# Splitting the high and low rows of a product: gMLP input projection of a two-layer streaming encoder

## The chip, the cores and the metric

The kernel runs on 1 core of one Trainium2 chip. The metric is the device time of one execution in microseconds (us), as a median over runs.

## The reference

Two layers of an encoder, over 512 prompt rows and 64 sample rows of width 1024. Layer 0 is a pooling and sparse-attention mixer followed by a mixture of experts; layer 1 is a gMLP mixer followed by a mixture of experts. The part around the change is the head of the layer 1 mixer ("mixer 2"):

```python
def rmsnorm(x, g):
    y = xf * lax.rsqrt(jnp.mean(xf * xf, axis=-1, keepdims=True) + RMS_EPS)
    return (y * g.astype(jnp.float32)).astype(x.dtype)

def gmlp_mixer(h, w_in, ln_g, ln_b, ws, bs, w_out):
    z = jax.nn.gelu(jnp.einsum('btd,de->bte', h, w_in))
    u, v = z[..., :GM_HALF], z[..., GM_HALF:]
    v = layernorm(v, ln_g, ln_b)
    ...
    return jnp.einsum('btc,cd->btd', gated, w_out), v
```

## The kernel before

The 576 rows lie in five tiles (four of 128 rows, the last of 64); NT is 5. A product of the projection is made of three: a value is kept as a high part, rounded to fp32r, and a low part, the remainder. `split_product` runs, for each of the 8 slices c of the inner dimension, high rows by high weights, high rows by low weights, and low rows by high weights, so 24 matmuls of 512 columns. Rows are hTh (high), hTl (low) and hTf (unrounded copy, in the tile named ring); weights are `high[q - 7]` and `dwl[:, q % 2]`.

The weights come in blocks q of 512 columns. Blocks 7 and 8 are the half v of the projection; `gm_in(n)` for n = 0 to 4 runs the five row tiles by block 7, and for n = 5 to 9 by block 8. Blocks 9 and 10 follow (`u_in`), then 11 and 12 (the output projection), and then layer 1's experts.

The engines around it, in their own written order:

- VectorE (DVE): after layer 0's experts it makes the low part of block 7 (L1274), then `norm(2, ...)`: for each tile `combine` (two passes, L1264 and L1266, whose second adds to s_res), then four small instructions (L949 to L952) and the normed row (L967, adds to s_h). The combine of tile j+1 stands ahead of the norm of tile j. After that VectorE waits for `ws_turn` and for the gelus.
- ScalarE (ACT): `split(7)` copies the block to its high part in two halves (each adds to s_hi); then `norm(2)`: for each j the square and root of tile j+1 (L679, L682), then `hT_copy(2, j)`, which copies the turned tile first to hTh and then to hTf (L654, two copies each) and adds to s_ht. After that come the gelus of `gm_in`, with `split(8)` between gelu 0 and gelu 1, and `split(9)` between gelu 5 and gelu 6.
- GpSimd (POOL): `hT_low(j)` (L592) waits for s_ht and subtracts hTh from hTf; then `weights_low(q)` for q = 8 to 12 (L586), two halves each, which adds to s_lo.
- TensorE (PE): `norm_turn(2, 0)` and `norm_turn(2, 1)` (8 transposes each, L1331), then `gm_in(0)`, turn 2, `gm_in(1)`, turn 3, `gm_in(2)`, turn 4, `gm_in(3)`, `gm_in(4)`, then `ws_turn` (8 transposes of another weight), then `gm_in(5)` to `gm_in(9)`. `gm_in(n)` for n below 5 waits for hTl of its tile (s_hl), for n of 4 or more for gelu n-4 (s_gev) as the four banks are used in turn, and the first product of a block q waits in `dense_ready(q)` for the block's low part (s_lo).
- SyncE (SP) issues the loads: block 9 once the products of block 7 are done (s_dwf), block 10 once those of block 8 are.

The matmul order of `split_product` (L1355, L1356):

```python
for n, (left, right) in enumerate(((hi, high[q - 7]), (hi, dwl[:, q % 2]), (lo, high[q - 7]))):
    ins = pe.matmul(acc, left[:, c, cols], right[:, c, :],
```

Of the kernel before, what the change touches and what calls it, by code (L numbers as in the profile page):

```python
# [6 lines left out]
F32 = mybir.dt.float32  # L7
# [87 lines left out]
def build(nc, a, out):  # L95

    es = ExitStack()
    with es:
# [155 lines left out]
        s_cache, s_gain, s_wr = sem("cache_loaded"), sem("gain_loaded"), sem("router_loaded")  # L254
        s_dw, s_dwf = [sem(f"dense_loaded{b}") for b in range(2)], sem("dense_used")
        s_pwl, s_gml = sem("pool_w_loaded"), sem("gmlp_small_loaded")
        s_ssq, s_h, s_tp, s_ht = sem("squares"), sem("rows_normed"), sem("rows_turned"), sem("hT_written")
        s_eps = sem("eps_set")
        s_gx, s_rt4, s_rc4 = sem("last_rows_by_gain"), sem("last_rows_turned"), sem("last_rows_copied")
# [264 lines left out]
        def _(pool):  # L524
# [69 lines left out]
            for l in range(2):  # L594
                pool.wait_ge(s_tabc, l + 1)
                for b in range(2):
                    pool.wait_ge(s_hst[b], 16 * ((3 - b) * (l + 1)))
                pool.wait_ge(s_tp, (2 * NT - 1) * (l + 1))
                pool.wait_ge(s_rt4, 2 * (l + 1))
                gather(l, 0, 0, 0)  # L600
                gather(l, 1, 1, 1)

                def step(i, b):
                    gather(l, i + 2, b, 2 * i + 2, i + 1)
                    scatter(l, i, b, 2 * i + 3)

                with pool.Fori(0, PAIRS // 2 - 1) as r:
                    step(2 * r, 0)
                    step(2 * r + 1, 1)
                gather(l, PAIRS, 0, 2 * PAIRS - 2, PAIRS - 1, o_xg[l])  # L610
                scatter(l, PAIRS - 2, 0, 2 * PAIRS - 1)
                scatter(l, PAIRS - 1, 1, 2 * PAIRS)

                pool.wait_ge(s_ovf, l + 1)
                npairs = pool.value_load(ovf[0:1, NOV + 1:NOV + 2], min_val=0, max_val=NOV // 2)
                with pool.If(npairs > 0):
                    pool.tensor_tensor(cell[:, 2 * l + 1:2 * l + 2], cell[:, 4:5], cell[:, 5:6], ALU.add).then_inc(o_cry[l], 1)
                    pool.wait_ge(s_sc[l][0], 16 * PAIRS // 2)
                    pool.nop().then_inc(o_fr[l], 1)
                    with pool.Fori(0, npairs) as m:  # L620
                        pool.wait_ge(o_t[l], m + 1)
                        carry(o_cry[l], 2 * l + 1, 7 * m + 1)
                        pool.tensor_copy(gix[:, 0, :], tab[:, bass.ds(m + PAIRS + 1, 1), :].rearrange("p a v -> p (a v)")).then_inc(o_cry[l], 1)
                        carry(o_cry[l], 2 * l + 1, 7 * m + 3)
                        pool.indirect_dma_start(xg[:, 0, :], None, h_rows[l], bass.IndirectOffsetOnAxis(ap=gix[:, 0, 0:1], axis=0),
                                                bounds_check=T - 1, oob_is_err=False).then_inc(o_xg[l], 16)
                        pool.wait_ge(o_y[l], 2 * m + 2)
                        carry(o_cry[l], 2 * l + 1, 7 * m + 4)
                        pool.tensor_copy(six[:, 0, :], tab[:, bass.ds(m + PAIRS, 1), :].rearrange("p a v -> p (a v)")).then_inc(o_cry[l], 1)
                        carry(o_cry[l], 2 * l + 1, 7 * m + 6)  # L630
                        pool.indirect_dma_start(y_rows[l], bass.IndirectOffsetOnAxis(ap=six[:, 0, 1:2], axis=0), yb[:, 0, :], None,
                                                bounds_check=2 * T - 1, oob_is_err=False).then_inc(o_sc[l], 16)
                        pool.wait_ge(o_sc[l], 16 * m + 16)
                        pool.wait_ge(o_xg[l], 16 * m + 32)
                        carry(o_cry[l], 2 * l + 1, 7 * m + 7)
                        pool.nop().then_inc(o_fr[l], 1)
                with pool.Else():
                    pass
                for b in range(2):
                    pool.wait_ge(s_sc[l][b], 16 * PAIRS // 2)  # L640
                pool.wait_ge(o_xg[l], 16)
                pool.nop().then_inc(s_moe[l], 1)
                if l == 0:
                    for j in range(NT):
                        hT_low(j, s_ht, TURNS[2])
                    pool.wait_ge(s_lo, 2)
                    for q in range(8, 13):
                        weights_low(q)


# [1 line left out]
        def _(act):  # L652
# [3 lines left out]
            def split(q):  # L656
                act.wait_ge(s_dw[q % 2], 16 * (q // 2 + 1))
                if q == 8:
                    act.wait_ge(s_res, 15)
                elif q > 8:  # L660
                    act.wait_ge(s_dwf, q - 1)
                for k in range(2):
                    copy(high[q - 7][:, 4 * k:4 * k + 4, :], dw[:, q % 2, 4 * k:4 * k + 4, :]).then_inc(s_hi, 1)

            def turned(j, dsts, low=None, at=None):
                low = 2 * (j % 2) if low is None else low
                at = T0[j] if at is None else at
                for dst in dsts:
                    for k in range(2):
                        ins = copy(dst[:, 4 * k:4 * k + 4, at:at + ROWS[j]],  # L670
                                   ps[low + k][:, :].rearrange("p (c t) -> p c t", c=4)[:, :, 0:ROWS[j]])
                return ins
# [11 lines left out]
            def hT_copy(n, j, low=None):  # L684
                act.wait_ge(s_tp, TURNS[n] + j + 1)
                if n in (1, 3):
                    turned(j, (hTn,), low, 0).then_inc(s_ht, 1)
                else:
                    turned(j, (hTh, hTf) if n == 2 else (hT,), low).then_inc(s_ht, 1)

            def last_copy(l, hf):
                act.wait_ge(s_rt4, 2 * l + hf + 1)
# [2 lines left out]
            def norm(n):  # L695
                before = lambda j: [0, 10, 15, 25, 30][n] - NT + j + 1
                ahead = n % 2 == 0
                if ahead:
                    square(n, 0, before(0))
                for j in range(NT):  # L700
                    if n == 3 and j == NT - 1:
                        last_copy(1, 0)
                    if not ahead:
                        square(n, j, before(j))
                    elif j + 1 < NT:
                        square(n, j + 1, before(j + 1))
                    if n == 3 and j == NT - 1:
                        last_copy(1, 1)
                    elif n < 4:
                        hT_copy(n, j)  # L710
# [186 lines left out]

            for n in range(2 * NT):
                j = n % NT
                if j == 1:  # L900
                    split(8 + n // NT)
                act.wait_ge(s_gps, n + 1)
                act.activation(v[0:ROWS[j], j, (n // NT) * 512:(n // NT + 1) * 512], ps[4 + n % 4][0:ROWS[j], :],
                               ACT.Gelu_apprx_tanh).then_inc(s_gev, 1)
# [34 lines left out]
        def _(dve):  # L939
# [331 lines left out]
            for k in range(2):  # L1271
# [2 lines left out]
                dve.tensor_tensor(dwl[:, 1, 4 * k:4 * k + 4, :], part, high[0][:, 4 * k:4 * k + 4, :].bitcast(F32),  # L1274
                                  ALU.subtract).then_inc(s_lo, 1)
            norm(2, lambda j: combine(0, j))

            dve.wait_ge(s_wst, 1)
            for k in range(2):
# [49 lines left out]
        def _(pe):  # L1329
# [19 lines left out]
            def split_product(acc, q, j, hi, lo, ready=None):  # L1349

                cols = slice(T0[j], T0[j] + ROWS[j])
                for c in range(C):
                    if ready is not None:
                        pe.wait_ge(ready, c + 1)
                    for n, (left, right) in enumerate(((hi, high[q - 7]), (hi, dwl[:, q % 2]), (lo, high[q - 7]))):  # L1355
                        ins = pe.matmul(acc, left[:, c, cols], right[:, c, :],  # L1356
                                        start=(c == 0 and n == 0), stop=(c == C - 1 and n == 2))
                return ins

            def plain_steps(bank, q, j, w, left, signal, n):  # L1360
# [373 lines left out]
            def gm_in(n):  # L1734
                q, j = 7 + n // NT, n % NT
                r = ROWS[j]
                if j == 0:
                    dense_ready(q)
                if n >= 4:
                    pe.wait_ge(s_gev, n - 3)  # L1740
                if n < NT:
                    pe.wait_ge(s_hl, j + 1)
                split_product(ps[4 + n % 4][0:r, :], q, j, hTh, hTl).then_inc(s_gps, 1)
                if j == NT - 1:
                    pe.wait_ge(s_gps, n + 1)
                    pe.nop().then_inc(s_dwf, 1)
# [26 lines left out]

            for n in range(2 * NT):
                gm_in(n)
                if n + 2 < NT:
                    norm_turn(2, n + 2)
                elif n == NT - 1:
                    ws_turn()
            u_in(0)  # L1780
            for n in range(C):
# [31 lines left out]
```

## Time and profile before

| what | value |
|---|---|
| median of 3 runs | 1124.54 us (1124.34 to 1125.65) |
| span of the profiled execution | 1124.2 us |
| TensorE busy | 925.5 us, 82% of the span |
| VectorE, ScalarE, GpSimd busy | 362.1, 274.2, 184.5 us |
| mean granted TensorE clock | 0.917 |

The profiled execution has no time of its own beside its span; the span is 0.3 us under the median of the runs. A start time in a row is in us from the start of the span. PE is TensorE's matmuls and PEld its weight loads, DVE is VectorE, ACT ScalarE, POOL GpSimd, and SPq is SyncE's queue of DMA issues. Matmuls are pipelined, so a matmul's row (0.39 us) overlaps the next; the pace is the distance of two starts.

### The profile page before, as it was taken

To read this page: it belongs to the slowest core of one execution; us is meant where nothing else is said; L and a number is where in the kernel's file an instruction comes from. 1 tells how busy PE (TensorE), PEld (TensorE's weight loads), DVE (VectorE), ACT (ScalarE), POOL (GpSimd) and SP (SyncE) were. 2 spreads that over 40 slices of the span, in tenths; PEclk is the share of its full clock that TensorE was granted. 3 is DMA by queue.
4 is the path that set the end of the run, shared out by engine and by line. 5 is a ranking of instruction groups with operands and counts; after the bars stand their busy time and mean duration, and the time that the engine had idled before them with its cause. 6 is when DMAs were issued, how large, how long until landed. Compare 5 with 4: busy or idle time off the path is not lost.

```text
span 1124.2 us, 12436 instructions
## 1 busy us (share of the span) xinstructions
PE 925.5 (82%) x4500; PEld 517.2 (46%) x4500; DVE 362.1 (32%) x906; ACT 274.2 (24%) x580; POOL 184.5 (16%) x260
## 2 busy tenths in 40 slices
PE   6999998999929997878855999999659988878750
PEld 4556554455523443333224779977524433323220
DVE  3048994443360111010029165323521110010017
ACT  4132224455412111011024333312211111111012
POOL 0000720000011221110102433330012220110110
PEclk9999998999969999889896999999769998989885
DMA  8210123500288999999966212054669999999926
GB/s 276 80 47 14 59 86 141 197 19 20 113 330 337 422 419 421 421 417 408 413 238 205 94 57 90 33 225 189 250 249 415 420 420 422 421 420 416 387 111 233
DMA packets 65786, 279.21 MB, mean 248 GB/s; under 512 B 14813, under 2 KB 21853, under 8 KB 39242
## 3 DMA queue, kind: packets, MB, share of 16 engines
q1 hardware_dynamic: 55946, 259.67, 58.6%
q0 software_dynamic: 9792, 18.90, 4.5%
q8 instruction: 31, 0.51, 0.2%
q14 instruction: 17, 0.14, 0.0%
HBM read 269.27 MB, written 26.03 MB: 263 GB/s over the span
## 4 chain that ended last, share of the span: by engine, by line
PE 57%; DMA 25%; DVE 6%; POOL 4%; ACT 4%; issue 2%; SPq 1%; POOLq 0%; ACTq 0%
DMA ring<-in_moe_w_up 22%; PE bank L1649 15%; PE bank L1367 12%; PE bank L1356 8%; PE bank L1331 5%; PE bank L1756 5%; PE bank L1662 4%; PE bank L1415 3%; PE bank L1479 1%; SPq L367 1%; PE bank L1547 1%; POOL mid L549 1%; PE bank L1514 1%; PE bank L1771 1%; DVE mid L967 1%
## 5 line engine op out<-in xcount | busy, mean ns | idle before, releaser
L1649 PE MATMUL bank<-ring,mid 128*64 128x512 f32 x928 | 236.5, 668 | 51.3 <-DMA ring<-in_moe_w_up 47.4
L1649 PEld LDWEIGHTS bank<-ring,mid 128*64 128x64 f32 x928 | 80.4, 153 | 204.1 <-issue 192.2
L654 ACT ACTIVATE mid<-bank 128x512 f32<-128x512 f32 (+6 forms) x182 | 84.7, 508 | 258.8 <-PE bank L1662 124.1
L1331 PE MATMUL bank<-con,mid 128*128 128x128 f32 (+2 forms) x614 | 96.5, 297 | 46.9 <-DVE mid L967 30.9
L1331 PEld LDWEIGHTS bank<-con,mid 128*128 128x128 f32 (+2 forms) x614 | 78.9, 180 | 93.3 <-issue 49.3
L1662 PE MATMUL bank<-ring,mid 128*64 128x512 f32 x464 | 106.0, 597 | 17.5 <-issue 13.1
L1233 DVE TENSOR_TENSOR mid<-mid,bank 128x256 f32<-128x256 f32 x32 | 13.5, 421 | 306.9 <-ACT mid L860 306.9
L1367 PE MATMUL bank<-dw,hT 128*128 128x402 f32 (+1 forms) x384 | 106.7, 462 | 0.6 <-PE bank L1367 0.6
L860 ACT ACTIVATE mid<-bank 128x256 f32<-128x256 f32 x32 | 12.3, 385 | 282.1 <-PE bank L1649 282.1
L1367 PEld LDWEIGHTS bank<-dw,hT 128*128 128x128 f32 (+1 forms) x384 | 58.2, 178 | 42.1 <-issue 8.7
L1367 PE MATMUL bank<-dw,ring 128*128 128x512 f32 (+1 forms) x192 | 69.5, 533 | 0.3 <-PE bank L1367 0.3
L1662 PEld LDWEIGHTS bank<-ring,mid 128*64 128x64 f32 x464 | 36.5, 136 | 67.0 <-issue 67.0
L565 POOL COPY six<-tab 128x2 int32 (+1 forms) x32 | 5.7, 178 | 369.2 <-DVE mid L1241 369.2
L1241 DVE COPY mid<-bank 128x512 f32<-128x512 f32 x32 | 22.1, 691 | 122.8 <-PE bank L1662 122.8
L586 POOL TENSOR_TENSOR dw_low<-dw,dw_high 128x2048 fp32r<-128x2048 f32 x10 | 47.9, 4812 | 72.5 <-ACT dw_high L654 72.5
L654 ACT ACTIVATE ring<-bank 128x128 f32<-128x128 f32 (+5 forms) x76 | 30.5, 425 | 102.1 <-PE bank L1367 63.4
L565 POOL COPY gix<-tab 128x2 int32 (+1 forms) x34 | 7.5, 220 | 259.6 <-DVE tab L1210 252.8
L679 ACT ACTIVATE mid<-x 128x1024 bf16<-128x1024 f32 (+1 forms) x25 | 26.4, 1055 | 60.4 <-DVE x L1266 28.9
L572 POOL DMA_INDIRECT mid<-h_rows,gix x34 | 35.9, 1056 | 17.9 <-issue 17.9
L1367 PEld LDWEIGHTS bank<-dw,ring 128*128 128x128 f32 (+1 forms) x192 | 26.6, 172 | 25.4 <-issue 21.2
L579 POOL DMA_INDIRECT y_rows<-mid,six x32 | 32.3, 1009 | 17.4 <-issue 17.4
L1356 PE MATMUL bank<-dw_high,hT_high 128*128 128x512 f32 (+1 forms) x80 | 32.4, 405 | 2.1 <-POOL dw_low L586 1.8
(209 smaller groups left out, 1194.5 us busy)
## 6 DMA issues: line engine op xcount, KB each, us to landing
ring<-in_moe_w_gate SPq DMA_DIRECT2D x58, 1024.0 KB, 12.0
ring<-in_moe_w_up SPq DMA_DIRECT2D x58, 1024.0 KB, 17.2
ring<-in_moe_w_down SPq DMA_DIRECT2D x58, 1024.0 KB, 18.9
hT<-in_moe_w_down SPq DMA_DIRECT2D x8, 1024.0 KB, 17.6
dw<-in_moe_w_gate SPq DMA_DIRECT2D x8, 1024.0 KB, 13.9
dw<-in_moe_w_up SPq DMA_DIRECT2D x8, 1024.0 KB, 16.3
dw<-in_gm_w_in SPq DMA_DIRECT2D x4, 2048.0 KB, 19.2
ring<-y_rows SPq DMA_DIRECT2D x8, 1024.0 KB, 7.9
```

Of the source, the lines that this page charges most:

```text
L572: pool.indirect_dma_start(xg[:, b, :], None, h_rows[l], bass.IndirectOffsetOnAxis(ap=gix[:, b, 0:1], axis=0), bounds_check=T - 1, oob_is_e ...
L579: pool.indirect_dma_start(y_rows[l], bass.IndirectOffsetOnAxis(ap=six[:, b, 1:2], axis=0), yb[:, b, :], None, bounds_check=2 * T - 1, oob_ ...
L586: pool.tensor_tensor(dwl[:, q % 2, 4 * k:4 * k + 4, :], part, high[q - 7][:, 4 * k:4 * k + 4, :].bitcast(F32), ALU.subtract).then_inc(s_lo, 1)
L654: return act.activation(dst, src, ACT.Copy, scale=scale)
L679: act.activation(junk[0:ROWS[j], :], x[0:ROWS[j], j, :], ACT.Square, scale=D ** -0.5, accum_out=st[0:ROWS[j], j:j + 1]).then_inc(s_ssq, 1)
L1331: return pe.transpose(dst, src, ident[0:k, 0:k])
L1356: ins = pe.matmul(acc, left[:, c, cols], right[:, c, :], start=(c == 0 and n == 0), stop=(c == C - 1 and n == 2))
L1367: ins = pe.matmul(acc, left(c), cols, start=(c == 0), stop=(c == C - 1))
L1415: ins = pe.matmul(unit_bank(n)[:, 0:HALF], dw[:, 0, c, g * P:(g + 1) * P], hT[:, c, (m % 2) * HALF:(m % 2 + 1) * HALF], start=(c == 0), st ...
L1649: ins = pe.matmul(ps[2 + b][64 * k:64 * k + 64, :].rearrange("p (w n) -> p w n", w=2), xT[:, b, c, 64 * k:64 * k + 64], w[:, k, :, c, :], ...
L1662: ins = pe.matmul(ps[6 + hf][64 * k:64 * k + 64, :], hhT[:, b, c, 64 * k:64 * k + 64], w[:, k, c, hf * 512:hf * 512 + 512], start=(c == 0) ...
L1756: ins = pe.matmul(ps[u_bank(n) + k][:, 0:HALF], w[:, c, cols], rows[:, c, k * HALF:(k + 1) * HALF], start=(c == 0 and i == 0), stop=(c == ...
```

## The change

- ScalarE signals each tile's high rows on their own semaphore, s_hth, and then copies hTf and signals s_ht as before.
- The products of block 7 use a new function: for all 8 slices first high rows by high and by low weights (16 matmuls, after s_hth), then the wait for the low rows (s_hl), then low rows by high weights (8 matmuls). The turns of tiles 2, 3 and 4 move inside the products of tiles 1, 2 and 3, after the first 8 matmuls of each.
- `split(8)` on ScalarE moves from behind gelu 0 into `norm(2)`, behind the square of tile 4 and ahead of the copies of tile 3.
- The low part of block 8 moves from GpSimd to VectorE, behind the norm of the last tile. GpSimd waits for it (s_lo at 4) and goes on with blocks 9 to 12.

```diff
@@ gpsimd
-                    pool.wait_ge(s_lo, 2)
-                    for q in range(8, 13):
+                    pool.wait_ge(s_lo, 4)
+                    for q in range(9, 13):
                         weights_low(q)
@@ scalar, hT_copy
                 if n in (1, 3):
                     turned(j, (hTn,), low, 0).then_inc(s_ht, 1)
+                elif n == 2:
+                    turned(j, (hTh,), low).then_inc(s_hth, 1)
+                    turned(j, (hTf,), low).then_inc(s_ht, 1)
                 else:
-                    turned(j, (hTh, hTf) if n == 2 else (hT,), low).then_inc(s_ht, 1)
+                    turned(j, (hT,), low).then_inc(s_ht, 1)
@@ scalar, norm
                     elif j + 1 < NT:
                         square(n, j + 1, before(j + 1))
+                        if n == 2 and j + 1 == NT - 1:
+                            split(8)
@@ scalar, gelus
             for n in range(2 * NT):
                 j = n % NT
-                if j == 1:
-                    split(8 + n // NT)
+                if n == NT + 1:
+                    split(9)
@@ vector
             norm(2, lambda j: combine(0, j))
+            for k in range(2):
+                dve.wait_ge(s_hi, 3 + k)
+                part = dw[:, 0, 4 * k:4 * k + 4, :]
+                dve.tensor_tensor(dwl[:, 0, 4 * k:4 * k + 4, :], part, high[1][:, 4 * k:4 * k + 4, :].bitcast(F32),
+                                  ALU.subtract).then_inc(s_lo, 1)
@@ tensor
+            def late_low_product(acc, q, j, hi, lo, between):
+
+                cols = slice(T0[j], T0[j] + ROWS[j])
+                pe.wait_ge(s_hth, j + 1)
+                for c in range(C):
+                    if c == C // 2:
+                        between()
+                    for n, right in enumerate((high[q - 7], dwl[:, q % 2])):
+                        pe.matmul(acc, hi[:, c, cols], right[:, c, :], start=(c == 0 and n == 0), stop=False)
+                pe.wait_ge(s_hl, j + 1)
+                for c in range(C):
+                    ins = pe.matmul(acc, lo[:, c, cols], high[q - 7][:, c, :], start=False, stop=(c == C - 1))
+                return ins
@@ tensor, gm_in
+                acc = ps[4 + n % 4][0:r, :]
                 if n < NT:
-                    pe.wait_ge(s_hl, j + 1)
-                split_product(ps[4 + n % 4][0:r, :], q, j, hTh, hTl).then_inc(s_gps, 1)
+                    late_low_product(acc, q, j, hTh, hTl, lambda: norm_turn(2, n + 1) if 1 <= n < NT - 1 else None).then_inc(s_gps, 1)
+                else:
+                    split_product(acc, q, j, hTh, hTl).then_inc(s_gps, 1)
@@ tensor, order
                 gm_in(n)
-                if n + 2 < NT:
-                    norm_turn(2, n + 2)
-                elif n == NT - 1:
+                if n == NT - 1:
                     ws_turn()
```

## Rows read from the trace of the kernel before

**Rows 1.** The chain that ended last, in order of time: start us, us, what
```profile
603.13 2.56 POOL hT_low L592
...
631.81 9.16 POOL dw_low L586 x2
...
668.94 13.03 PE bank L1756 x96
...
891.64 31.69 DMA ring<-in_moe_w_up
```
**Rows 2.** PE, instructions in order of time: start, us, line, [idle before <-releaser]
```profile
603.51 1.97 PE L1331 MATMUL bank<-con,mid 128*128 128x128 f32 x8 [2.57 <-DVE mid L967]
605.82 0.76 PE L1356 MATMUL bank<-dw_high,hT_high 128*128 128x512 f32 x1 [0.34 <-POOL hT_low L592]
606.38 0.63 PE L1356 MATMUL bank<-dw_low,hT_high 128*128 128x512 f32 x1
606.81 0.63 PE L1356 MATMUL bank<-dw_high,hT_low 128*128 128x512 f32 x1
...
612.80 1.04 PE L1331 MATMUL bank<-con,mid 128*128 128x128 f32 x8
613.60 0.48 PE L1356 MATMUL bank<-dw_high,hT_high 128*128 128x512 f32 x1
...
631.98 0.39 PE L1356 MATMUL bank<-dw_high,hT_low 128*128 128x512 f32 x1
632.21 0.40 PE L1356 MATMUL bank<-dw_high,hT_high 128*64 128x512 f32 x1
...
638.20 1.06 PE L1331 MATMUL bank<-con,ring 128*128 128x128 f32 x8 [0.30 <-PE bank L1356]
641.01 0.49 PE L1356 MATMUL bank<-dw_high,hT_high 128*128 128x512 f32 x1 [1.75 <-POOL dw_low L586]
```
**Rows 3.** Turns of tiles 0 and 1 on PE: ns min/median/max, first and last start
```profile
L1331 PE MATMUL bank<-con,mid x16: 421/421/478, 599.0 to 605.1; 128*128 128x128 f32 x16
```
**Rows 4.** Busy time by stretch; third from the right, PEclk, is the granted clock
```profile
605.60:608.50 2.90, 2.68 (x6) 2.15 (x7) 2.83 (x4) 2.38 (x5) 0.91 (x2) 0.50 0.54 63
608.50:612.80 4.30, 4.30 (x19) 3.52 (x18) 4.20 (x5) 1.05 (x3) 1.82 (x1) 0.95 0.00 0
```
**Rows 5.** ACT, instructions in order of time
```profile
616.98 0.29 ACT L682 ACTIVATE st<-st,eps 64x1 f32<-64x1 f32 x1
...
626.74 0.66 ACT L654 ACTIVATE hT_high<-bank 128x256 fp32r<-128x256 f32 x2 [4.43 <-PE bank L1331]
...
629.26 0.60 ACT L903 ACTIVATE mid<-bank 128x512 f32<-128x512 f32 x1
629.76 3.71 ACT L654 ACTIVATE dw_high<-dw 128x2048 fp32r<-128x2048 f32 x2
```
**Rows 6.** DVE, instructions in order of time
```profile
586.02 4.50 DVE L1274 TENSOR_TENSOR dw_low<-dw,dw_high 128x2048 fp32r<-128x2048 f32 x2 [3.56 <-ACT dw_high L654]
...
603.38 3.38 DVE L1264 SCALAR_TENSOR_TENSOR x<-ring,gates,x 128x1024 f32<-128x1024 f32 x1
...
619.35 1.28 DVE L967 SCALAR_TENSOR_TENSOR mid<-x,st,gain 64x1024 f32<-64x1024 f32 x1
```
**Rows 7.** POOL, instructions in order of time
```profile
622.38 2.39 POOL L592 TENSOR_TENSOR hT_low<-ring,hT_high 128x1024 fp32r<-128x1024 f32 x1 [3.50 <-ACT ring L654]
...
650.88 10.18 POOL L586 TENSOR_TENSOR dw_low<-dw,dw_high 128x2048 fp32r<-128x2048 f32 x2 [9.92 <-ACT dw_high L654]
```
**Rows 8.** SP's issues in order of time; last row: landing of the loads of dw, 540:660
```profile
552.40 17.20 SPq L350 DMA_DIRECT2D dw<-in_gm_w_in  x2
...
DMA to landing us min/median/max: 10.8/27.6/32.1
```
**Rows 9.** PE in layer 1's experts, instructions in order of time
```profile
828.53 9.87 PE L1649 MATMUL bank<-ring,mid 128*64 128x512 f32 x32 [1.33 <-ACT mid L654]
...
865.80 3.65 PE L1662 MATMUL bank<-hT,mid 128*64 128x512 f32 x16 [0.65 <-issue]
```

More of the change, by code:

```diff
@@ L256, in build @@
         s_pwl, s_gml = sem("pool_w_loaded"), sem("gmlp_small_loaded")
+        s_hth = sem("hT_high_written")
         s_ssq, s_h, s_tp, s_ht = sem("squares"), sem("rows_normed"), sem("rows_turned"), sem("hT_written")
```

## The prediction

> **What bounds the kernel now.** I read the chain that ended last first, and in it the stretch of the change, from the first normed row of mixer 2 to the first product of block 9. It goes from GpSimd's low rows of tile 0 (603.13) over TensorE's products to GpSimd's low weights of block 8 (631.81, 9.16 us), then to TensorE again, which reaches block 9 at 668.94 [rows 1]. Then I read TensorE instruction by instruction and looked for idle time, since only that can be won where it carries the chain [rows 2]. There are two idle places that the change touches: 0.34 us ahead of the first product, until the low rows of tile 0 are there, and 1.75 us ahead of the first product of block 8, until the low weights are there. Between them TensorE is busy without a break except for 0.30 us behind product 4. So the most that the change can win is bounded by these two places, about 2.5 us; the amount of matmuls is the same before and after.
>
> **Term 1: the wait for the low weights of block 8.** Before, ScalarE copies the block's high part behind gelu 0, from 629.76, and GpSimd subtracts from 631.81 to 640.97 [rows 1, 5]. TensorE turns the other weight at 638.20 and starts product 5 at 641.01 [rows 2]. Without the wait product 5 would follow the turns as product 1 follows those of tile 2: 612.80 to 613.60, 0.80 us for eight of the same shape [rows 2]. That puts it at 639.00, 2.01 us earlier. Is the low part ready? I follow the new order.
>
> ScalarE: turn 2 now stands inside product 1, behind 8 matmuls. The pace is 0.23 us (631.98 to 632.21) [rows 2], so it comes 1.84 us later. With the 0.24 us of term 2 it starts at 612.80 - 0.24 + 1.84 = 614.40 and ends at 615.44. Before, the root of tile 4 ended 617.27 - 613.84 = 3.43 us behind the end of turn 2 [rows 2, 5]; so now at 618.87. The copy of block 8 takes 3.71 us [rows 5] and ends at 622.6. It must have been loaded: it was issued by 552.40 + 17.20 = 569.6 and the slowest such load landed 32.1 us after its issue, so by 601.7 [rows 8].
>
> VectorE: the norm of tile 4 ended at 620.63, 3.36 us behind its root [rows 5, 6], so now at 622.2. Two halves of the low part took 4.50 us for block 7, against 9.16 us on GpSimd [rows 1, 6]: done at 626.8. TensorE needs it at 638.8. The cover is 12 us, which the next paragraphs may eat into without any cost; if it were all gone, the old wait of 2.0 us would be back. So term 1 is 2.01 us. Its lower bound is 1.75 us, the idle time itself; its upper bound is 2.01 us, since nothing else is taken out at this place.
>
> **Term 2: the start of product 0.** Turn 1 stays ahead of it in TensorE's queue, and that waits for VectorE (2.57 us idle before 603.51) [rows 2], so the earlier high rows of tile 0 can't start it at once. The turns of tile 1 start 0.22 us apart, the last at 605.1 [rows 2, 3], so a product without a wait can start at 605.3 instead of 605.82: 0.52 us. At this time the granted clock is 0.50, the level of 1.2 GHz, and goes to the other between 608.5 and 612.8, where its mean is 0.95 [rows 4]. Matmuls before it are 0.43 us apart (606.38 to 606.81), after it 0.23 us [rows 2]. If the clock rises at the same moment, 0.52 us at the slow pace do the work of 0.52 x 0.23 / 0.43 = 0.28 us: won is 0.24 us. If the rise comes along, all 0.52 us are won. Lower bound 0.16 us (only the 0.34 us of idle time, at the slow pace). I take 0.24 us, since the turns ahead of it, which stay where they are, also belong to the work before the rise.
>
> **Term 3: the new order in the products.** Same 24 matmuls, same turns of 0.80 us. Added are waits inside a product: one for the low rows in each of five, and the turn's two in each of three, 8 places. The nearest row is the border of products 3 and 4, where waits stood too: the starts are 0.23 us apart, the plain pace [rows 2]. So I cost them at nothing. The upper bound is the 0.30 us of a wait that follows the queue's own work [rows 2], 8 x 0.30 = 2.4 us. Ready in time? Product 2 starts one product and one turn (24 x 0.23 + 0.80 = 6.3 us) behind product 1, at 612.56 + 6.3 = 618.9, product 3 at 625.2, product 4 at 631.6.
>
> - ScalarE's copy of block 8 (3.71 us) now stands ahead of the copies of tile 3. These start at 622.6 and, at no more than twice tile 4's 0.66 us for two, high rows are there by 623.9 and both by 625.2 [rows 5]. Product 3 needs the high ones at 625.2, 1.3 us to spare.
> - GpSimd needs 2.39 us for the low rows of tile 3 [rows 7], so 627.6, and product 3 asks for them 16 matmuls and a turn in, 3.7 + 0.8 us, at 629.7. But VectorE's second half runs 624.5 to 626.8. A VectorE pass that took 3.38 us instead of 1.28 us began at 603.38, inside GpSimd's 603.13 to 605.68 [rows 1, 6]: one waits for the other. At worst GpSimd starts at 626.8 and is done at 629.2, still 0.5 us early.
> - Turn 4 starts at 625.2 + 1.8 = 627.0. From the copies of a turned tile 4 to the end of gelu 0 it was 629.86 - 626.74 = 3.12 us [rows 5], so gelu 0 ends at 628.1 + 3.1 = 631.2, and product 4 waits for it at 631.6. Only 0.4 us to spare; before it was 2.4 us. If this cover is gone it costs what is missing, and up to 1 us by a ScalarE that is as late as a second turned tile would make it.
>
> The Trainium skill (SBUF — State Buffer, "SBUF: two separate sides") calls the port that VectorE and GpSimd share "an exclusive lock, not a bandwidth split", held for a whole instruction. This speaks against giving VectorE a pass while GpSimd makes low rows; by it the sum is the same 0.5 us to spare at worst, and the stretched pass at 603.38 agrees with it. If VectorE were the one to wait, block 8 would be ready at 629 instead of 627, and is asked for at 639.
>
> **Behind it.** Block 9: ScalarE and GpSimd finish its low part at 661.06 [rows 7], and TensorE now asks at 668.94 - 2.25 = 666.7 [rows 1]; 5 us to spare, so the gain is passed on. Block 10's load, the gelus and the experts' loads of layer 1 all hang on TensorE's own progress. These experts end in waits for weights (31.69 us from 891.64) [rows 1], but the stream of loads is released by products that come earlier as well, so it moves as a whole.
>
> **Sum.** 2.01 + 0.24 + 0 = 2.25 us. The profiled span goes from 1124.2 to 1121.95 us; the runs' median lies 0.3 us above the span, so 1122.3 us. 0.2% of the time is 2.25 us, about what a measurement of this kernel can tell from no change, and my sum falls right on that line.
>
> **The rivals.**
>
> - *The waits inside the products cost (the other side).* If each of the 8 places empties TensorE, the gain is gone from 0.28 us each. For it: 0.65 us of idle time without a named releaser ahead of a matmul whose input was ready [rows 9]. At that price 8 x 0.65 - 2.25 = 2.95 us slower, 1127.5 us; slower by over 0.2% from 0.56 us each. Against: the 0.23 us at the border of products 3 and 4. 0.06.
> - *The change does nothing*: with 0.30 us at each place it is 1124.7 us, or the wait of 1.75 us turns up again at block 9. Against: 5 us to spare there. 0.09.
> - *A cover is gone*: gelu 0 or the low rows of tile 3 come up to 1 us late, 1123.3 us. For it: 0.4 and 0.5 us to spare. 0.13.
> - *More than the two places*: the rise of the clock comes along (another 0.28 us), and in layer 1 the first product of the experts, which took 9.87 us partly at the slow clock [rows 9] and releases a load, meets its rise sooner: half a microsecond more. 1121.5 us. For it: one execution of a stretch is one case of where the rise falls. 0.12.
> - *The forecast*, 1122.3 us, alone 1121.9 to 1122.7: 0.60.
>
> The Trainium skill (TensorE: Matmul & The Clock Gate, "Part 1: The HAM clock gate (the "warmup" mystery)") describes a clock that is granted by how busy TensorE has been; closing the 0.34 us gap can then only help, which would be the fourth case. The fall from 0.43 to 0.23 us between matmuls agrees that the clock follows the work here.
>
> **How the numbers follow.** The range leaves out the first rival and part of the second, and takes in the clock: 1121.3 to 1124.3 us. The forecast is cut by the 0.2% line: half of its 0.60 lies beyond. Faster: 0.30 + 0.12 = 0.42. Same: 0.30 + 0.13 + 0.09 = 0.52. Slower: 0.06.
>
> **What would show it.** In the profile of the changed kernel: VectorE's two passes onto dw_low right behind the last norm, near 622 to 627, and no wait of TensorE for GpSimd's dw_low; product 5 within 1 us of the turn of the other weight; product 0 starting within 0.1 us of the end of the turns of tile 1; turns 2 to 4 in the middle of products, later by 1.6 us, 1.6 us and 1.4 us; starts 0.23 us apart at the turn from high to low rows. Wrong would make it: idle time of TensorE at that turn, a wait for gelu 0 ahead of product 4, or a stretch from 603.5 to block 9 that is shorter by 2.2 us while the end of the program is not.

## The result and the profile after

The changed kernel took 1121.07 us (median of 12 runs, 1117.85 to 1124.72), the kernel before in the same comparison 1125.29 us (12 runs, 1122.13 to 1128.47). The ratio is 0.9964, with a 95% interval of 0.9948 to 0.9980, so 2.3 to 5.9 us faster. The medians are 4.2 us apart, where 2.25 us were forecast. The direction and the place were forecast; the time lies 0.23 us under the range, and 1.2 us under the forecast.

The span of the profiled execution is 1120.7 us, and that execution's time was 1122.54 us: 1.8 us lie around a span, and so they do in every later profile.

The chain that ended last in the changed kernel, from the last product of block 7 on (start us, us, what), answers to [rows 1]; GpSimd's low weights have left it:

```profile
638.01 1.86 PE bank L1382 x8
641.23 27.33 PE bank L1367 x120
668.87 13.03 PE bank L1783 x96
```

TensorE in the changed kernel, instructions in order of time, for [rows 2]. L1379 are the products with high rows, L1382 those with low rows, L1367 those of block 8:

```profile
605.63 1.97 PE L1342 MATMUL bank<-con,mid 128*128 128x128 f32 x8 [2.58 <-DVE mid L973]
607.25 0.77 PE L1379 MATMUL bank<-dw_high,hT_high 128*128 128x512 f32 x1
...
612.70 0.40 PE L1379 MATMUL bank<-dw_low,hT_high 128*128 128x512 f32 x1
612.93 0.85 PE L1382 MATMUL bank<-dw_high,hT_low 128*128 128x512 f32 x3
...
632.36 1.98 PE L1382 MATMUL bank<-dw_high,hT_low 128*128 128x512 f32 x8
634.17 0.40 PE L1379 MATMUL bank<-dw_high,hT_high 128*64 128x512 f32 x1
...
640.16 1.06 PE L1342 MATMUL bank<-con,ring 128*128 128x128 f32 x8 [0.30 <-PE bank L1382]
640.98 0.48 PE L1367 MATMUL bank<-dw_high,hT_high 128*128 128x512 f32 x1
```

Both idle places are gone. Product 5, the first of block 8, starts 0.82 us behind the turns of the other weight, where it was 2.81 us: 1.99 us won, against 2.01 forecast. The product of tile 0 starts 1.62 us behind the turns of tile 1, where it was 2.31 us: 0.69 us earlier, against 0.52 forecast. From high to low rows the starts are 0.23 us apart (612.70 to 612.93), the plain pace: the wait inside a product costs nothing.

The other engines of the changed kernel, for [rows 5 to 7], in order of time; ScalarE:

```profile
620.76 0.29 ACT L683 ACTIVATE st<-st,eps 64x1 f32<-64x1 f32 x1
620.96 3.70 ACT L655 ACTIVATE dw_high<-dw 128x2048 fp32r<-128x2048 f32 x2
624.57 1.05 ACT L655 ACTIVATE hT_high<-bank 128x512 fp32r<-128x512 f32 x2
...
633.04 2.07 ACT L909 ACTIVATE mid<-bank 128x512 f32<-128x512 f32 x4
```

VectorE:

```profile
622.68 1.28 DVE L973 SCALAR_TENSOR_TENSOR mid<-x,st,gain 64x1024 f32<-64x1024 f32 x1
623.88 4.48 DVE L1286 TENSOR_TENSOR dw_low<-dw,dw_high 128x2048 fp32r<-128x2048 f32 x2
```

GpSimd:

```profile
626.66 3.94 POOL L593 TENSOR_TENSOR hT_low<-ring,hT_high 128x1024 fp32r<-128x1024 f32 x1 [4.46 <-ACT ring L655]
631.81 1.29 POOL L593 TENSOR_TENSOR hT_low<-ring,hT_high 128x512 fp32r<-128x512 f32 x1 [1.21 <-ACT ring L655]
```

This execution reached the turns of tile 1 at 605.63 instead of 603.51, 2.1 us later, before anything that the change touches; so its times stand 2.1 us behind those of the kernel before. VectorE's low part ends at 628.36, 12.6 us ahead of product 5. GpSimd's low rows of tile 3 took 3.94 us instead of 2.39, since VectorE's second half ran until 628.36. They ended at 630.60, 1.8 us ahead of 632.36. Gelu 0, the first of the four in ScalarE's last row, ended at 633.6 and product 4 started at 634.17: 0.5 us to spare, against 0.4 forecast.

A single execution can also mislead. The two traces reach block 9 at nearly the same time (668.94 and 668.87), yet the changed kernel ends 3.5 us sooner. Of the chain behind it, in the kernel before:

```profile
799.16 2.85 PE bank L1479 x16
...
828.53 9.87 PE bank L1649 x32
```

The changed kernel:

```profile
799.10 1.98 PE bank L1504 x16
...
826.41 8.77 PE bank L1674 x32
```

The same 16 matmuls took 2.85 us in one and 1.98 us in the other, the first product of the experts 9.87 and 8.77 us. The granted clock of these stretches, in the third column from the right, is lower in the kernel before (busy time by stretch):

```profile
799.00:802.00 3.00, 2.84 (x17) 2.77 (x17) 0.66 (x4) 1.70 (x5) 0.00 (x0) 0.67 0.95 328
828.50:834.00 5.50, 5.47 (x14) 1.90 (x16) 0.00 (x0) 1.19 (x1) 0.90 (x1) 0.50 1.01 425
```

The changed kernel:

```profile
799.00:801.00 2.00, 1.90 (x16) 1.86 (x16) 0.27 (x2) 1.63 (x5) 0.00 (x0) 1.00 0.99 377
826.40:831.00 4.60, 4.59 (x14) 1.57 (x16) 0.00 (x0) 1.16 (x1) 0.88 (x1) 0.63 1.01 420
```

Whether that belongs to the change or to the execution is the question of the experiments.

### The profile page after: what moved, and what is told of

Read it like the earlier page. It is cut to its first block, busy times and chain, and to the rows that moved or that the text cites. A ratio compares the mean times of both kernels' runs of the same rounds, so it can differ in the third digit from the quotient of the medians.

```text
span 1120.7 us, 12436 instructions
## 1 busy us (share of the span) xinstructions
PE 921.8 (82%) x4500; PEld 514.2 (46%) x4500; DVE 367.9 (33%) x908; ACT 274.0 (24%) x580; POOL 176.5 (16%) x258
## 4 chain that ended last, share of the span: by engine, by line
PE 59%; DMA 24%; DVE 7%; ACT 3%; POOL 3%; issue 2%; SPq 1%; POOLq 0%; ACTq 0%
DMA ring<-in_moe_w_up 22%; PE bank L1674 15%; PE bank L1392 12%; PE bank L1367 7%; PE bank L1342 5%; PE bank L1783 5%; PE bank L1687 4%; PE bank L1440 3%; PE bank L1379 2%; SPq L368 1%; PE bank L1504 1%; PE bank L1572 1%; POOL mid L550 1%; DVE mid L973 1%; PE bank L1539 1%
## 5 line engine op out<-in xcount | busy, mean ns | idle before, releaser
L1239 DVE TENSOR_TENSOR mid<-mid,bank 128x256 f32<-128x256 f32 x32 | 13.5, 421 | 307.8 <-ACT mid L866 307.8
L587 POOL TENSOR_TENSOR dw_low<-dw,dw_high 128x2048 fp32r<-128x2048 f32 x8 | 38.7, 4864 | 77.4 <-ACT dw_high L655 77.4
L1084 DVE CUSTOM_DVE_ANT_0 mid<-bank,ring 128x128 f32<-128x128 f32 (+4 forms) x40 | 16.9, 459 | 51.9 <-PE bank L1539 51.9
```

The source lines that it names most:

```text
L587: pool.tensor_tensor(dwl[:, q % 2, 4 * k:4 * k + 4, :], part, high[q - 7][:, 4 * k:4 * k + 4, :].bitcast(F32), ALU.subtract).then_inc(s_lo, 1)
```

## The experiments

In all of them I read two durations from the starts on TensorE: the *stretch*, from the turns of tile 1 to the first product of block 9, and the *rest*, from there to the end of the span. The stretch holds all that the change touches.

### Both kernels again

Nothing edited.

> The changed kernel once more, nothing edited. In the first pair of profiles the stretch from the turns of tile 1 to the first product of block 9 shrank from 65.4 to 63.2 us, and the rest of the program, from block 9 to the end, from 455.3 to 451.8 us. Theory A (local): the change is worth the 2.2 us of its own stretch; the 3.5 us of the rest lie where the granted clock happened to fall and rise in that execution, and belong to no kernel. Then the stretch is again 63.2 us (within 0.7 us, by where the clock rises in product 0), the rest is anything from 450 to 457 us, and the ratio lies near 0.998. Theory B (systematic): moving the later stages 2 us ahead also moves them to a better place against the clock. Then the rest is again within 0.7 us of 451.8 us and the ratio is 0.9965 or less.

> The kernel before, nothing edited, as the measure of what timing a kernel against itself gives. Theory A: stretch 65.4 us within 0.7 us, rest anywhere from 450 to 457 us and so not reliably 455.3 us, ratio 1.000 within 0.0015. Theory B: rest again within 0.7 us of 455.3 us.

> The kernel before, one more look. In two profiles its idle 1.75 us ahead of product 5 was followed by block 8 in 27.9 us, at the full clock. Theory A: it is 27.9 us again, and the wait costs 2.0 us and no more. Theory C: in some executions the clock falls behind this wait as well, block 8 takes up to 29.5 us, and the change is worth more than its 2.2 us in those.

> The same as the look before it: 27.9 us for block 8 by theory A, up to 29.5 us by theory C in this or another of the looks. The rest of the program, from block 9 to the end, was 455.3 and 450.6 us in two looks; again anywhere from 450 to 457 us.

> The changed kernel for the third time. Its stretch from the turns of tile 1 to block 9 was 63.2 and 62.2 us, against 65.0 to 65.4 us in four profiles of the kernel before. If its mean is 2.2 us shorter, as predicted, this one is 63.1 us and the ratio of this call is near 0.998; if the product of tile 0 also gains by where the clock rises, 62.2 to 62.7 us and 0.9975.

> One more look at the changed kernel: the stretch is 62 to 63.3 us, block 8 takes 27.9 us, the clock rises 1.8 to 4.3 us behind the start of product 0, and the rest of the program is anywhere from 450 to 457 us.

> The same as the look before it: stretch 62 to 63.3 us, the rest of the program anywhere from 450 to 457 us.

| kernel | stretch, one value for each profile | mean | rest |
|---|---|---|---|
| before | 65.43, 65.33, 65.42, 65.00, 65.65, 64.90, 64.89 | 65.23 | 455.3, 450.6, 455.2, 454.6, 450.4, 450.8, 451.9 |
| changed | 63.24, 62.19, 63.09, 62.20, 63.23 | 62.79 | 451.8, 453.1, 451.9, 450.9, 452.0 |

(The last three values of before were taken later, below.)

The ratios: the changed kernel 0.9971 (0.9953 to 0.9990) and 0.9975 (0.9957 to 0.9993), the kernel before against itself 0.9996 (0.9976 to 1.0015). The stretch is 2.44 us shorter in the mean, about 0.5 us either way, and the two sets of values don't meet. The rest scatters by 4.9 us among profiles of one and the same kernel. In the second profile of the kernel before, the 16 matmuls took 1.98 us as in the changed kernel, and the first product of the experts 9.08 us; of its chain:

```profile
800.06 1.98 PE bank L1479 x16
...
827.48 9.08 PE bank L1649 x32
```

So the local theory holds for what the first pair of traces seemed to show: those 3.5 us are of the execution. The theory that the later stages are always better placed in the changed kernel falls; that they are so more often is not excluded. The 16 matmuls took 2.8 to 3.1 us in three of the seven profiles of the kernel before, those with the rests of 454.6 to 455.3 us, and 1.98 us in all five of the changed kernel. But the changed kernel with 18 transposes added (below) had them slow too:

```profile
798.15 3.31 PE bank L1504 x16
```

The kernel with turn 1 inside product 0 (below) took 3.52 us for them. So the slow case does not belong to the kernel before alone, and twelve profiles are too few to say how often each kernel meets it. The idle 1.75 us of the kernel before was followed by block 8 in 27.9 us in all seven profiles, so nothing here bears out theory C.

The stretch varies with the moment at which the clock rises in product 0; I take for it the start of the first matmul whose row is shorter than at the slow clock. In the changed kernel's first profile that was 4.0 us behind the product's start, in its fourth 1.9 us. The 2.1 us between them, at matmuls 0.43 instead of 0.23 us apart, make the 1.0 us between 63.24 and 62.20. The latter, busy time by stretch:

```profile
604.80:606.60 1.80, 1.80 (x6) 1.46 (x5) 1.76 (x2) 1.43 (x3) 0.53 (x1) 0.50 1.27 151
606.60:613.00 6.40, 6.40 (x29) 5.31 (x28) 6.23 (x8) 2.08 (x5) 2.67 (x1) 0.98 0.01 1
```

and TensorE's instructions in order of time, from the start of product 0:

```profile
604.79 0.78 PE L1379 MATMUL bank<-dw_high,hT_high 128*128 128x512 f32 x1
...
606.64 0.49 PE L1379 MATMUL bank<-dw_high,hT_high 128*128 128x512 f32 x1
606.97 0.39 PE L1379 MATMUL bank<-dw_low,hT_high 128*128 128x512 f32 x1
```

### Block 8 alone

From the kernel before, only what the change does for block 8; GpSimd's and the gelus' side of it, as in the change, is left out here:

```diff
...
+                        if n == 2 and j + 1 == NT - 1:
+                            split(8)
...
+            for k in range(2):
+                dve.wait_ge(s_hi, 3 + k)
+                part = dw[:, 0, 4 * k:4 * k + 4, :]
+                dve.tensor_tensor(dwl[:, 0, 4 * k:4 * k + 4, :], part, high[1][:, 4 * k:4 * k + 4, :].bitcast(F32),
+                                  ALU.subtract).then_inc(s_lo, 1)
```

> From the kernel before: only the second part of the change, block 8 copied inside the norm and its low part made by VectorE; the products keep the old order, with the low rows awaited ahead of each. If the two parts add up without touching each other, this alone gives term 1: the idle 1.75 us ahead of product 5 is gone and the stretch is 63.4 us. My theory: ScalarE's copy of block 8 now delays the copies of tile 3 to about 622.9, VectorE's second half is running by then, GpSimd's low rows of tile 3 come at 627.5 instead of 624.8 and product 3, which asks for them at 626.6, waits 1.0 us. Then the stretch is 64.4 us, with a wait of PE for hT_low of about 1 us, and the ratio near 0.999.

Ratio 0.9983 (0.9967 to 0.9999), stretch 64.12 us. Product 5 again follows the turns by 0.82 us, 1.99 us won; and product 3 now waits for the low rows of tile 3. TensorE in order of time:

```profile
628.56 1.09 PE L1338 MATMUL bank<-con,mid 64*128 64x64 f32 x8
630.19 0.50 PE L1363 MATMUL bank<-dw_high,hT_high 128*128 128x512 f32 x1 [0.53 <-POOL hT_low L592]
```

GpSimd:

```profile
625.84 4.29 POOL L592 TENSOR_TENSOR hT_low<-ring,hT_high 128x1024 fp32r<-128x1024 f32 x1 [4.11 <-ACT ring L654]
```

VectorE:

```profile
623.42 4.48 DVE L1282 TENSOR_TENSOR dw_low<-dw,dw_high 128x2048 fp32r<-128x2048 f32 x2
```

The wait ahead of product 3 is 0.53 us, against 1.0 us expected. Still the stretch is 1.1 us shorter than the mean of the kernel before, so this part alone keeps more than half of its 1.99 us. The mechanism is the one I expected: the low rows of tile 3 took 4.29 us while VectorE's pass ran. That is what the order by high and low rows is for once block 8 is moved: it asks for these rows 3.7 us and a turn later.

### The order alone

From the changed kernel, with `split(8)` behind gelu 0 and the low part of block 8 on GpSimd, as before (GpSimd's and VectorE's lines are left out here):

```diff
-                        if n == 2 and j + 1 == NT - 1:
-                            split(8)
...
-                if n == NT + 1:
-                    split(9)
+                if j == 1:
+                    split(8 + n // NT)
```

> From the changed kernel: only its first part, high rows ahead of low ones and the turns inside the products; block 8 is copied behind gelu 0 and its low part made by GpSimd, as before. If the order alone brings something, the stretch shrinks by 0.2 to 0.5 us. My theory: turn 4 comes 1.4 us later inside product 3, so gelu 0, the copy of block 8 and GpSimd's two halves all end 1.4 us later, near 642.4, and product 5 waits for them 3.5 us instead of 1.75 us. Then the stretch is 66.8 us and the ratio near 1.001.

Ratio 1.0023 (1.0005 to 1.0041), stretch 68.43 us, where 66.8 us was expected. Against the kernel before, the stretch is 3.2 us longer, and so is the time: 3.2 us by the means, 1.2 us either way. TensorE's wait is the 3.5 us that I expected, and the granted clock fell behind it. TensorE in order of time:

```profile
641.09 1.06 PE L1335 MATMUL bank<-con,ring 128*128 128x128 f32 x8 [0.30 <-PE bank L1375]
645.67 0.50 PE L1360 MATMUL bank<-dw_high,hT_high 128*128 128x512 f32 x1 [3.51 <-POOL dw_low L587]
...
646.27 0.63 PE L1360 MATMUL bank<-dw_high,hT_low 128*128 128x512 f32 x1
646.69 0.63 PE L1360 MATMUL bank<-dw_high,hT_high 128*128 128x512 f32 x1
```

Busy time by stretch, the clock again third from the right:

```profile
645.60:649.60 4.00, 3.93 (x10) 3.13 (x11) 0.00 (x0) 0.00 (x0) 0.01 (x1) 0.57 0.99 355
649.60:675.00 25.40, 25.28 (x111) 19.17 (x109) 11.61 (x16) 6.09 (x7) 11.10 (x2) 1.00 0.04 16
```

Matmuls 0.43 us apart from 646.3 to 649.3, and block 8 took 29.54 us instead of 27.9. Neither part does the change's whole work alone: one gives a wait to product 3, the other makes the wait ahead of product 5 longer.

### The same with the wait filled

```diff
                 ins.then_inc(s_wst, 1)
+                for g in range(31):
+                    turn(ps[3][:, (g % 4) * P:(g % 4 + 1) * P], ident, P)
```

> The kernel with only the order changed, and 31 transposes more behind the turns of the other weight, into a bank that nothing reads, so that TensorE works through its wait for the low weights. Without them the wait was 3.5 us and the products of block 8 took 29.5 us instead of 27.9 us, for the granted clock fell behind it. Theory A (an idle stretch costs its length and, from some length on, the clock behind it): block 8 takes 27.9 us again, the stretch from the turns of tile 1 to block 9 is 66.8 us instead of 68.4 us, and the time falls by about 1.6 us. Theory B (the fall had nothing to do with the idle stretch): block 8 takes 29.5 us again and the time stays.

Ratio 1.0000 (0.9984 to 1.0016), stretch 66.54 us, block 8 in 27.87 us. TensorE in order of time:

```profile
640.33 3.55 PE L1335 MATMUL bank<-con 128*128 128x128 f32 x31
644.04 0.51 PE L1360 MATMUL bank<-dw_high,hT_high 128*128 128x512 f32 x1 [0.16 <-POOL dw_low L587]
```

Busy time of a stretch behind it:

```profile
644.00:652.00 8.00, 7.96 (x35) 6.63 (x36) 1.47 (x3) 2.20 (x2) 0.00 (x0) 1.00 0.64 231
```

Product 5 starts as late as without the filling (4.61 against 4.58 us behind the turns), and the 1.7 us of the fallen clock are back. So the fall came from the idle stretch, as far as one profile with it and one without can show.

### Turn 1 inside product 0

```diff
             norm_turn(2, 0)
-            norm_turn(2, 1)
...
-                    if c == C // 2:
+                    if c == at:
...
+ ... lambda: norm_turn(2, n + 1) if n < NT - 1 else None, 2 if n == 0 else 4)
```

> From the changed kernel: turn 1 no longer stands ahead of product 0 but inside it, after its first 4 matmuls. In the changed kernel product 0 starts 6.2 us after the first turn of tile 0, since turn 1 waits for VectorE's row; the high rows of tile 0 are copied 3.1 us after that turn. Theory A (each microsecond of the stretch is a microsecond of the time): product 0 starts at 3.2 us, works at the slow clock, and the stretch from the turns of tile 0 to block 9 (69.9 us before, 67.8 and 66.7 us in two profiles of the changed kernel) falls to 64.5 to 66 us; ratio 0.995 to 0.9965. Theory B (the start does not matter, since the next turns wait for VectorE's rows): the turn of tile 2 waits inside product 1 and the stretch stays within 0.5 us of 67.2 us, ratio 0.997.

Ratio 0.9958 (0.9942 to 0.9974), the lowest of all, but not apart from the changed kernel's. Product 0 starts 3.24 us behind the first turns, as expected; TensorE in order of time:

```profile
600.82 1.97 PE L1342 MATMUL bank<-con,mid 128*128 128x128 f32 x8 [17.30 <-DVE mid L973]
604.06 0.77 PE L1379 MATMUL bank<-dw_high,hT_high 128*128 128x512 f32 x1 [1.27 <-ACT hT_high L655]
```

From the turns of tile 0 to block 9 it took 66.64 us, where the changed kernel took 67.34 us in the mean of five profiles (66.74 to 67.79). That is neither theory's number. No turn waits inside a product, as theory B wanted, and 0.7 us of the 2.9 us by which product 0 is earlier arrive. The clock rose 5.7 us behind the start of product 0, which is 8.9 us behind the turns of tile 0; in the changed kernel it rose 8.0 to 10.2 us behind them, 9.2 us in the mean. So the rise did not come earlier with the product. What the earlier start bought were the four matmuls ahead of turn 1, done at the slow pace: they save 4 x 0.23 = 0.9 us of later work as an estimate, less some for turn 1, which starts 0.5 us later. One profile can't say what it is in the mean.

### The won 2 us given back, and 12 us added

The 18 and the 108 transposes stand at the same place as the 31 above, in the changed kernel.

> The changed kernel with 18 transposes more behind the turns of the other weight, so that product 5 starts 2.0 us later, about as it did before, with TensorE at work in between. Theory A (the change is worth what its stretch is shorter by): 2.0 us of the gain are gone, the stretch from the turns of tile 1 to block 9 is 64.2 to 65.3 us, and the time is within 1 us of the kernel before, ratio 0.9985 to 1.000. Theory D (most of the measured gain comes from elsewhere, for instance the placement of later stages or another cost of the old order): the time stays 1.5 us or more below the kernel before, ratio 0.9985 or less.

> The changed kernel with 108 transposes more behind the turns of the other weight, into a bank that nothing reads: product 5 starts 12.0 us later, with TensorE at work in between. Theory A: a microsecond in this stretch is a microsecond of the time; against the three timings of the changed kernel (mean 1121.7 us) the time rises by 12.0 us, within 1.5 us, and the stretch from the turns of tile 1 to block 9 is 74 to 75.3 us. Theory E: the stages behind multiply it, as 2.5 us less in the stretch went with 3.3 us less in the time; then it rises by 15 us or more.

> A look at the kernel before, for the rest of the program from block 9 to the end: 455.3, 450.6, 455.2 and 454.6 us in four looks, against 451.8, 453.1, 451.9, 450.9 and 452.0 us in five looks at the changed kernel. Theory A: both kernels have the same rest, and further looks at the kernel before fall at 451 to 453 us as often as at 455 us. Theory E: it is 454.5 us or more again.

> As the look before it: theory A, the rest is 450 to 456 us with no preference; theory E, 454.5 us or more.

> As the look before it: theory A, the rest is 450 to 456 us with no preference; theory E, 454.5 us or more.

TensorE in order of time with 18 more, then with 108 more:

```profile
637.28 1.06 PE L1342 MATMUL bank<-con,ring 128*128 128x128 f32 x8 [0.30 <-PE bank L1382]
638.18 2.13 PE L1342 MATMUL bank<-con 128*128 128x128 f32 x18
640.07 0.48 PE L1367 MATMUL bank<-dw_high,hT_high 128*128 128x512 f32 x1
```

```profile
638.49 1.06 PE L1342 MATMUL bank<-con,ring 128*128 128x128 f32 x8 [0.30 <-PE bank L1382]
639.39 11.95 PE L1342 MATMUL bank<-con 128*128 128x128 f32 x108
651.10 0.47 PE L1367 MATMUL bank<-dw_high,hT_high 128*128 128x512 f32 x1
```

With 18 more product 5 starts 2.79 us behind the turns, as in the kernel before (2.81 us), and the ratio is 1.0001 (0.9983 to 1.0018), against 0.9975 of the changed kernel in the same comparison: by the means of 12 runs each, 2.8 us slower, 1.6 us either way, for 1.97 us in front of product 5. The gain is gone, so it is this place that carries most of it. Theory D's ratio of 0.9985 or less is met only at the lower edge of the interval. The stretch in the one profile was 64.18 us, as the clock rose early.

With 108 more the stretch is 74.80 us, 12.0 us over the changed kernel's mean, and the ratio 1.0102 (1.0086 to 1.0118). Against the three timings of the changed kernel, 36 runs with a mean of 1121.66 us, the mean of its 6 runs is 13.5 us higher, 0.9 us either way. That is at the edge of theory A's 12.0 within 1.5, and under theory E's 15. But set against the kernel before in the same comparison it is 11.4 us slower, 1.2 us either way, for a stretch that is 9.6 us longer; with the 3.2 us by which the changed kernel is faster over all timings, that makes 14.6 us, about 1.4 us either way. So theory E's multiple is not excluded by the times. The three further profiles of the kernel before had a rest of 450.4, 450.8 and 451.9 us, so theory E's 454.5 us falls: the mean of seven is 452.7 us, that of five profiles of the changed kernel 452.0 us.

## Why the prediction was wrong, point by point

- *Direction, place, and term 1: right.* 1.99 us in the traces against 2.01. The low weights of block 8 were ready 12.6 us early, against the 12 us of cover.
- *Term 2, the start of product 0: too small, in two ways.* The sum in it is off: if 0.52 us at the slow pace do the work of 0.28 us, then 0.28 us are won, and not 0.52 - 0.28 = 0.24 us (its lower bound, 0.16 us, has the same slip and would be 0.18 us). And the product starts 0.69 us earlier, not 0.52 us; the same rule then gives 0.69 x 0.23 / 0.43 = 0.37 us. From the turns of tile 1 to those of the other weight the mean of seven profiles is 34.52 us before, that of five 34.10 us after: 0.42 us. The fourth rival had the rise of the clock come along with the product. The profiles don't show that: behind the turns of tile 1, which stay where they were, it rose after 4.6 us in the mean before (3.3 to 5.9 us) and after 4.7 us in the changed kernel (3.5 to 5.6 us). At a scatter of over 2 us the means settle this only roughly.
- *Term 3, waits inside the products: right*, at nothing. The covers were 0.5 us for gelu 0 (0.4 forecast) and 1.8 us for the low rows of tile 3 (forecast 2.1 us, 0.5 at worst). The lock between VectorE and GpSimd took 1.5 us from GpSimd, less than the whole half that the worst case counted.
- *Sum:* 2.44 us measured in the stretch, 2.25 forecast, so the mechanism was right and its size nearly so.
- *The step that failed is the last, from the sum to a time and a range.* The range reached 1.0 us (0.09%) below the forecast. I had taken 0.2% as what a measurement can tell, and the kernel before against itself bears that out (0.9976 to 1.0015, 0.2% to each side), but I did not let the range be that wide. Single runs scatter with a standard deviation of 2.5 us in the kernel before and 1.8 us in the changed one; as an estimate from these, a median of 12 runs wants about 1.5 us on each side. The median of three that I started from (1124.54 us) was such a draw too: 12 runs gave 1125.29 us, and over 121 runs the kernel before reaches from 1120.0 to 1129.5 us, with a mean of 1124.8 us. So medians 4.2 us apart came out of a stretch that is 2.44 us shorter.
- *What was luck.* I took 0.3 us for what lies around a span; it is 1.8 us, so the profiled execution was itself a long one of its kernel (1124.2 + 1.8 = 1126.0 us). Putting only this right would have moved the forecast to 1123.75 us, further from the result. And the miss by 0.23 us is itself a matter of which 12 runs are taken: the medians of the other two timings of the changed kernel are 1121.50 us, inside the range, and 1121.16 us, outside it.
- *What stays open.* Over all timings (38 runs of the changed kernel, 121 of the kernel before) the difference of the means is 3.2 us, 0.7 us either way; taken within each comparison it is 4.2, 3.2 and 2.4 us. Against the 2.44 us of the stretch, about 0.8 us have no place in the prediction's terms. The added 12 us that became 13.5 us or more point the same way, but the order alone doesn't (3.2 us in the stretch, 3.2 us in the time). Whether a microsecond here is worth more than one in the time, whether the changed kernel meets the slow case of the 16 matmuls less often, or whether all of it is scatter, the runs don't settle; the rest in the profiles (0.7 us apart, at a scatter of 2 us) is too coarse for it.

## What to carry to other kernels

Price the idle places of a chain that a change closes, and add them: here that gave the gain of the stretch within 0.2 us, while the measured time moved by 0.8 us more (all runs) to 1.8 us more (the first comparison). Before a forecast is given a range, look at how far single executions of the same kernel lie apart, and read a second profile of the kernel before: the 2.85 against 1.98 us for the same matmuls, outside the edited stretch, came from the execution and not from the edit. Moving a block's preparation earlier and ordering the products so that the late input is asked for last belong together: the first alone brought a new wait of 0.53 us, and the second alone made the old wait longer.

## What the runs showed of the hardware

- TensorE's clock fell to 1.2 GHz behind an idle stretch of 3.5 us, about 0.6 us after the work had begun again, at a price of 1.7 us on top of the wait (one profile). It didn't fall behind 1.75 us in seven profiles, nor where transposes filled the 3.5 us (one profile). The Trainium skill (TensorE: Matmul & The Clock Gate, "Part 1: The HAM clock gate (the "warmup" mystery)") ties the clock to how busy the engine has been; the trace with the filled wait agrees.
- GpSimd's subtraction of 128x1024 took 3.94 and 4.29 us instead of 2.39 us when it began during a VectorE pass with two inputs, while VectorE's two halves took 4.48 us, the same as the 4.50 us without a neighbour. The one that came second paid alone, and its row shows longer work, not idle time. The Trainium skill (SBUF — State Buffer, "SBUF: two separate sides") describes a pair of ports that one of the two engines holds for a whole instruction while the other is blocked; these traces agree.
- Identical code, from the start of the span to the turns of tile 0 of mixer 2, took 598.2 to 602.2 us over the profiles. From block 9 to the end, seven profiles of one kernel took 450.4 to 455.3 us.
